# RMS-norm statistics by f32 additions and one ones-matmul, and the last tile's down projection piece by piece

## The edit

Eighteen pieces (the six of the first two tiles of F0, the six of the first two tiles of F1, the six of D that are woven into F1) get their statistics in another way: ScalarE squares the eight chunks in four instructions of two chunks, VectorE adds the eight chunks in seven f32 additions (the last rounds to bf16), and one ones-matmul sums over the partitions. The points at which statistics, sums and norms stand in the up and down steps are moved, the up half of a step uses three banks in place of two, and D's first piece per tile two in place of three. The last tile of F1 has four weight tiles of the down projection on chip and goes through them piece by piece, the last piece cut in two of 226 positions (`SEG`), with the final norm and the store of a segment woven into the steps of the next one; the last segment's final norm is shared by VectorE and GpSimd (the last block of the diff is GpSimd's), and its store is cut in five, two of them issued by ScalarE.

```diff
-        b["sq"] = [at(153440, "F1_sq0", [128, KC, PM], BF16), at(25920, "F1_sq1", [128, KC, PM], BF16)]
+        b["sq"] = [at(153440, "F1_sq0", [128, KC, PM], BF16), at(79168, "F1_sq1", [128, KC, PM], BF16)]
+        b["wd"] += [at(25920, "F1_wd2", [128, FCH, 256], BF16), at(207104, "F1_wd3", [128, FCH, 256], BF16)]
...
-D_UP = 36
-D_DN = {1: (6, 11, 12), 2: (16, 20, 21)}
+D_UP = 40
+D_SUM = 51
+D_ST = 58
+D_DN = {1: (4, 8, 8), 2: (13, 17, 17)}
+def fold(mi):
+    return mi < NM - 1
+SUM1, ST1 = 0, 7
+NORM0 = 7
+SQ2 = 8
+NORM1 = 15
+SUM2, ST2 = 23, 30
+NORM2 = 32
+UB = (4, 2, 3)
...
+SEG = ((0, 0, 456), (1, 456, 456), (2, 912, 226), (2, 1138, 226))
...
-    e.wait_ge(b["s_sq"], s + 1)
+    if fold(mi):
+        e.wait_ge(b["s_ch"], 7 * (s + 1))
+    else:
+        e.wait_ge(b["s_sq"], 4 * s + 4)
     if s:
         e.wait_ge(b["s_ln"], s)
     if li == 1:
         e.wait_ge(d_ln, min(3 * mi + 6, 9))
     sq = f_sq(li, mi, j)
+    if fold(mi):
+        e.matmul(bank[7][:, 0:n], lhsT=ones[:, :], rhs=sq[:, 0, 0:n], start=True, stop=True).then_inc(b["s_st"], 1)
+        return
...
-            if f == 1:
-                if mi:
-                    stats(mi - 1, 2)
-                elif li == 0:
-                    pe_A_stats2(e, NA - 1)
+            if f == 1 and li == 0 and mi == 0:
...
-                    if oc == KC + 4:
+                    if 3 * f + pi == D_ST:
...
-                if cu >= 2:
-                    e.wait_ge(b["s_am"], cu - 1)
+                if cu >= 3:
+                    e.wait_ge(b["s_am"], cu - 2)
+                if mi and f == 0 and pi == 0:
+                    e.wait_ge(b["s_ad"], 24 * mi - 2)
                 for c in range(KC):
-                    mm = e.matmul(bank[2 + cu % 2][:, 0:n], lhsT=w[:, c, (2 + q) * 128:(3 + q) * 128],
+                    mm = e.matmul(bank[UB[pi]][:, 0:n], lhsT=w[:, c, (2 + q) * 128:(3 + q) * 128],
                                   rhs=b["xn"][:, c, 1 + m0:1 + m0 + n], start=(c == 0), stop=(c == KC - 1))
                 mm.then_inc(b["s_up"], 1)
+                if mi and 3 * f + pi in (ST1, ST2):
+                    stats(mi - 1, 1 if 3 * f + pi == ST1 else 2)
...
+                    if fold(mi) and u - 24 * mi == 22:
+                        stats(mi, 0)
+                if not fold(mi) and og == 3 and j >= 1:
                     stats(mi, j - 1)
     if li == 1:
-        stats(NM - 1, 2)
+        pe_E(e)
+def pe_E(e):
+    b = FB[1]
+    def stats(t):
+        n = SEG[t][2]
+        sq = seg_sq(t)
+        if t:
+            e.wait_ge(e_ln, t)
+        else:
+            e.wait_ge(b["s_ln"], 6)
+        if t < 3:
+            e.wait_ge(e_ch, 7 * (t + 1))
+            e.matmul(bank[7][:, 0:n], lhsT=ones[:, :], rhs=sq[:, 0, :], start=True, stop=True).then_inc(e_st, 1)
+            return
+        e.wait_ge(e_ch, 26)
+        e.matmul(bank[7][:, 0:n], lhsT=ones[:, :], rhs=sq[:, 0, :], start=True, stop=False)
+        e.wait_ge(e_sq, 16)
+        e.matmul(bank[7][:, 0:n], lhsT=ones[:, :], rhs=sq[:, 6, :], start=False, stop=False)
+        e.wait_ge(e_sq, 17)
+        e.matmul(bank[7][:, 0:n], lhsT=ones[:, :], rhs=sq[:, 7, :], start=False, stop=True).then_inc(e_st, 1)
+    for t, (j, m0, n) in enumerate(SEG):
+        for oc in range(KC):
+            og, q = divmod(oc, 2)
+            u = 48 + 8 * t + oc
+            if t == 0 and q == 0:
+                if og < 2:
+                    e.wait_ge(b[f"s_wd{og}_in"], 16 * 5)
+                else:
+                    e.wait_ge(e_wd[og - 2], 16)
+            e.wait_ge(b["s_ad"], u - 2)
+            if u == 48:
+                e.wait_ge(b["s_am"], 3 * FCH * NM - 2)
+            for c in range(FCH):
+                if oc == 0:
+                    e.wait_ge(b["s_am"], 3 * (FCH * (NM - 1) + c) + j + 1)
+                mm = e.matmul(bank[DB[u % 3]][:, 0:n], lhsT=b["wd"][og][:, c, q * 128:(q + 1) * 128],
+                              rhs=b["a"][:, c, m0:m0 + n], start=(c == 0), stop=(c == FCH - 1))
+            mm.then_inc(b["s_dg"], 1)
+            if t and oc == 1:
+                stats(t - 1)
+    stats(3)
...
-        return bank[4 + oc % 3]
+        return bank[5 + oc % 2]
...
+                if mi:
+                    if U == ST1 + 1:
+                        fin(mi - 1, 1)
+                    if SQ2 <= U < SQ2 + 4:
+                        act_F_sq(e, li, mi - 1, 2, (U - SQ2,))
+                    if U == ST2 + 1:
                         fin(mi - 1, 2)
-                    elif li == 0:
-                        act_A_fin2(e, NA - 1)
                 if li == 1 and mi + 1 < NM:
-                    k = 3 * f + pi - D_UP - KC
-                    if 1 <= k <= 2:
-                        act_D_sq(e, 3 * mi + 3, 2 * k - 2)
-                        act_D_sq(e, 3 * mi + 3, 2 * k - 1)
-                    if k == 5:
+                    if D_UP + KC <= U < D_UP + KC + 2:
+                        k = U - D_UP - KC
+                        act_D_sq(e, 3 * mi + 3, 2 * k)
+                        act_D_sq(e, 3 * mi + 3, 2 * k + 1)
...
+def act_E(e):
+    b = FB[1]
+    def sq(t, c0, c1):
+        e.wait_ge(b["s_ad"], 48 + 8 * t + c1)
+        if c0 == 0:
+            if t >= 2:
+                e.wait_ge(e_st, t - 1)
+            else:
+                e.wait_ge(b["s_st"], 6)
+        e.activation(out=seg_sq(t)[:, c0:c1, :], in_=seg_x(t)[:, c0:c1, :], func=AF.Square).then_inc(e_sq, 1)
+    def fin(t):
+        n = SEG[t][2]
+        r = seg_rstd(t)
+        e.wait_ge(e_st, t + 1)
+        if t == 3:
+            e.wait_ge(e_nv, 8)
+        e.activation(out=r, in_=bank[7][:, 0:n], func=AF.Ln, scale=1.0 / D, bias=EPS).then_inc(e_ln, 1)
+        e.wait_ge(e_ln, t + 1)
+        e.activation(out=r, in_=r, func=AF.Exp, scale=-0.5).then_inc(e_rs, 1)
+    for t in range(4):
+        sq(t, 0, 2)
+        if t:
+            fin(t - 1)
+        sq(t, 2, 4)
+        sq(t, 4, 6)
+        if t < 3:
+            sq(t, 6, 8)
+        else:
+            sq(t, 6, 7)
+            sq(t, 7, 8)
+    fin(3)
+    for c0, c1 in ((5, 6), (6, 8)):
+        e.wait_ge(e_np, c1 - 5)
+        e.dma_start(out=seg_out(3, c0, c1), in_=seg_x(3)[:, c0:c1, :]).then_inc(e_out, 16)
...
+def dve_sum(e, acc, sq, i, sem):
+    last = i == 6
+    e.tensor_tensor(out=sq[:, 0, :] if last else acc, in0=sq[:, 0, :] if i == 0 else acc, in1=sq[:, i + 1, :], op=ALU.add
+                    ).then_inc(sem, 1)
+def dve_F_sum(e, li, mi, j, i):
+    b = FB[li]
+    s = 3 * mi + j
+    n = f_pieces(m_sz[mi])[j][1]
+    e.wait_ge(b["s_sq"], 4 * s + (i + 1) // 2 + 1)
+    if i:
+        e.wait_ge(b["s_ch"], 7 * s + i)
+    dve_sum(e, b["rstd"][j][:, 0:n], f_sq(li, mi, j), i, b["s_ch"])
...
-                st = 3 * f + pi - 2
-                if mi and 0 <= st < 24:
-                    dve_F_norm(e, li, mi - 1, st // 8, st % 8)
-                if li == 0 and mi == 0 and 4 <= st < 12:
-                    dve_A_norm2(e, NA - 1, (st - 4,))
+                U = 3 * f + pi
+                if mi:
+                    if SUM1 <= U < SUM1 + 7:
+                        dve_F_sum(e, li, mi - 1, 1, U - SUM1)
+                    if SUM2 <= U < SUM2 + 7:
+                        dve_F_sum(e, li, mi - 1, 2, U - SUM2)
+                    for j, u0 in enumerate((NORM0, NORM1, NORM2)):
+                        if u0 <= U < u0 + 8:
+                            dve_F_norm(e, li, mi - 1, j, U - u0)
+                if li == 0 and mi == 0 and 6 <= U < 14:
+                    dve_A_norm2(e, NA - 1, (U - 6,))
+                if li == 1 and mi + 1 < NM and D_SUM <= U < D_SUM + 7:
+                    dve_D_sum(e, 3 * mi + 3, U - D_SUM)
...
+                    if fold(mi):
+                        for i in {20: range(4), 21: range(4, 7)}.get(u - 24 * mi, ()):
+                            dve_F_sum(e, li, mi, 0, i)
...
+                            for i in ((), (0,), (1, 2), (3, 4, 5, 6))[o] if 0 <= o < 4 else ():
+                                dve_D_sum(e, 3 * mi + 3 + k, i)
...
+def dve_E(e):
+    b = FB[1]
+    def sums(t, ks):
+        for k in ks:
+            e.wait_ge(e_sq, 4 * t + (k + 1) // 2 + 1)
+            if k:
+                e.wait_ge(e_ch, 7 * t + k)
+            sq = seg_sq(t)
+            end = k == (6 if t < 3 else 4)
+            e.tensor_tensor(out=sq[:, 0, :] if end else seg_rstd(t), in0=sq[:, 0, :] if k == 0 else seg_rstd(t),
+                            in1=sq[:, k + 1, :], op=ALU.add).then_inc(e_ch, 1)
+    def norm(t, cs):
+        for c in cs:
+            if c == 0:
+                e.wait_ge(e_rs, t + 1)
+            e.scalar_tensor_tensor(out=seg_x(t)[:, c, :], in0=seg_x(t)[:, c, :], scalar=vcol(32 + c), in1=seg_rstd(t),
+                                   op0=ALU.mult, op1=ALU.mult).then_inc(e_nv, 1)
+    for t, (j, m0, n) in enumerate(SEG):
+        if t < 3:
+            e.wait_ge(b[f"s_x{j}_in"], 16 * (NM - 1))
+        for oc in range(KC):
+            u = 48 + 8 * t + oc
+            e.wait_ge(b["s_dg"], u + 1)
```

(89 more changed lines are left out.)

55 lines of the change are left out of this document (35 added, 20 removed).

## What the kernel has to compute

```python
def rmsnorm(x, w):
    y = x * lax.rsqrt(jnp.mean(x * x, axis=-1, keepdims=True) + EPS)
    return y * w

def conv_ffn(xn, w_up, conv_w, conv_b, w_down):   # w_up 1024 x 5632, w_down 2816 x 1024
    g, u = jnp.split(xn @ w_up, 2, axis=-1)
    g = dwconv3(g, conv_w) + conv_b
    return (jax.nn.silu(g) * u) @ w_down

for i in range(2):
    x = x + mixer_i(rmsnorm(x, norm_w[i, 0]))     # 0: gated convolution, 1: dilated attention
    x = x + conv_ffn(rmsnorm(x, norm_w[i, 1]), ...)
return rmsnorm(x, final_norm)
```

## The kernel as it stood

| | before |
|---|---|
| time, median of 3 runs | 3184.64 us (3181.49 to 3743.59) |
| profiled execution, span of the slowest core | 3178.1 us (cores 3172.3 to 3178.1) |
| TensorE matmul busy | 3095.3 us, 97%, 18776 matmuls |
| VectorE busy | 1803.9 us, 57%, 2745 instructions |
| ScalarE busy | 1167.5 us, 37%, 1742 instructions |
| share of the chain that ended last | TensorE 93%, VectorE 2% |
| granted TensorE clock, mean by core | 0.991 to 0.993 |

### Profiler output for the unedited kernel

The page is one execution under the profiler, slowest core; times in us unless marked ns, Lnnn a source line. Parts: engine busy times, 40 slices in busy tenths (PEclk is TensorE's granted clock), DMA queues, the critical chain, the costliest instruction groups (busy, mean ns, idle before and its releaser), DMA issues.

```text
span 3178.1 us, 53763 instructions; the slowest of 8 cores (3172.3 to 3178.1 us)
## 1 busy us (share of the span) xinstructions
PE 3095.3 (97%) x18776; PEld 1691.1 (53%) x18776; DVE 1803.9 (57%) x2745; ACT 1167.5 (37%) x1742; POOL 517.4 (16%) x712
## 2 busy tenths in 40 slices
PE   6999999999999999999999999978999999999997
PEld 3545454555455545556777777744555445545553
DVE  3676766661576167515575756567663476438632
ACT  2333333440443054303454545454441444134411
POOL 0000000000000000004666666670000000000000
PEclk9999999999999999999999999989999999999999
DMA  9252232654556446544010100143545485445422
GB/s 204 98 132 93 87 104 59 105 125 88 97 125 132 94 84 146 118 88 112 12 35 11 32 15 20 26 111 75 90 77 129 107 124 143 100 112 125 104 53 89
DMA packets 64371, 292.32 MB, mean 92 GB/s; under 512 B 10224, under 2 KB 39792, under 8 KB 44528
## 3 DMA queue, kind: packets, MB, share of 16 engines
q0 software_dynamic: 16224, 124.26, 24.5%
q1 hardware_dynamic: 46592, 147.74, 15.2%
q10 hardware_dynamic: 1296, 16.88, 1.4%
HBM read 329.93 MB, written 81.63 MB: 129 GB/s over the span
## 4 chain that ended last, share of the span: by engine, by line
PE 93%; DVE 2%; DMA 1%; issue 1%; ACT 1%; POOL 0%; another core or an unknown queue 0%; DVEq 0%; SPq 0%; ACTq 0%; POOLq 0%
PE bank L828 19%; PE bank L812 19%; PE bank L806 19%; PE bank L726 11%; PE bank L950 10%; PE bank L957 5%; PE bank L740 4%; PE bank L1002 2%; PE bank L978 2%; PE bank L897 2%; PE bank L757 1%; DMA F_w<-ffn_up 1%; DMA vecs_sb<-vecs 1%; PE bank L687 0%; PE bank L702 0%
## 5 line engine op out<-in xcount | busy, mean ns | idle before, releaser
L806 PE MATMUL bank<-F_xn,F_w 128*128 128x458 bf16 (+2 forms) x3168 | 677.8, 357 | 4.8 <-DMA F_w<-ffn_up 2.8
L812 PE MATMUL bank<-F_xn,F_w 128*128 128x456 bf16 (+2 forms) x3168 | 676.1, 357 | 4.1 <-DVE F_a L1452 4.0
L828 PE MATMUL bank<-F_a,F_wd 128*128 128x456 bf16 (+2 forms) x3168 | 614.0, 355 | 0.0
L806 PEld LDWEIGHTS bank<-F_xn,F_w 128*128 128x128 bf16 x3168 | 310.2, 98 | 308.2 <-issue 9.5
L812 PEld LDWEIGHTS bank<-F_xn,F_w 128*128 128x128 bf16 x3168 | 309.1, 98 | 308.5 <-issue 9.7
L828 PEld LDWEIGHTS bank<-F_a,F_wd 128*128 128x128 bf16 x3168 | 308.6, 97 | 300.3
L1169 ACT ACTIVATE F_t<-F_t 128x456 f32<-128x456 f32 (+2 forms) x396 | 230.6, 582 | 641.5 <-DVE F_t L1463 641.4
L1452 DVE TENSOR_TENSOR F_a<-bank,F_t 128x456 bf16<-128x456 f32 (+2 forms) x396 | 250.3, 632 | 270.1 <-ACT F_t L1169 268.6
L1503 DVE TENSOR_TENSOR F_x<-bank,F_x 128x456 f32<-128x456 f32 x144 | 91.0, 632 | 487.2 <-PE bank L828 487.2
L950 PE MATMUL bank<-C_hn,C_w 128*128 128x512 bf16 x1536 | 360.7, 379 | 2.3 <-DVE C_kt L1559 2.3
L726 PE MATMUL bank<-A_xn,A_wci 128*128 128x458 bf16 (+2 forms) x1728 | 343.4, 358 | 3.2 <-DVE A_xn L1366 2.8
(11 more groups left out here) (99 smaller groups left out, 2301.3 us busy)
## 6 DMA issues: line engine op xcount, KB each, us to landing
F_w<-ffn_up POOLq DMA_DIRECT2D x66, 1024.0 KB, 10.5
F_wd<-ffn_down POOLq DMA_DIRECT2D x24, 1408.0 KB, 12.2
F_x<-x_d SPq DMA_DIRECT2D x15, 1832.0 KB, 13.1
x_d<-A_x ACTq DMA_DIRECT2D x9, 1832.0 KB, 6.3
x_d<-F_x SPq DMA_DIRECT2D x9, 1832.0 KB, 11.2
A_x<-x_tiles SPq DMA_DIRECT2D x8, 1832.0 KB, 12.3
x_d<-D_xs SPq DMA_DIRECT2D x6, 1832.0 KB, 7.2
out<-F_x SPq DMA_DIRECT2D x6, 1832.0 KB, 6.7
```

What stands on the lines that cost most here:

```text
L806: mm = e.matmul(bank[cu % 2][:, 0:n + 2], lhsT=w[:, c, q * 128:(q + 1) * 128], rhs=b["xn"][:, c, m0:m0 + n + 2], start=(c == 0), stop=(c = ...
L812: mm = e.matmul(bank[2 + cu % 2][:, 0:n], lhsT=w[:, c, (2 + q) * 128:(3 + q) * 128], rhs=b["xn"][:, c, 1 + m0:1 + m0 + n], start=(c == 0), ...
L828: mm = e.matmul(bank[DB[u % 3]][:, 0:n], lhsT=b["wd"][wn % 2][:, c, q * 128:(q + 1) * 128], rhs=b["a"][:, c, m0:m0 + n], start=(c == 0), s ...
```

## On the chip

New time over old: 0.9945, so faster.

| | before | changed |
|---|---|---|
| time, median of 5 runs | 3184.64 us (lowest 3181.49) | 3162.17 us (3159.65 to 3168.72) |
| ratio of the comparable runs | | 0.9945, 95% interval 0.9934 to 0.9956 |
| profiled execution, slowest core | 3178.1 us | 3160.5 us |
| the eight cores' spans | 3172.3 to 3178.1, mean 3175.3 | 3146.7 to 3160.5, mean 3153.0 |
| matmuls, TensorE busy | 18776, 3095.3 us | 18808, 3071.3 us |

The change makes the kernel 0.55% faster; 1.3% was forecast, 3144 us with a range that ended at 3163. The interval of the ratio corresponds to 14 to 21 us. The medians lie 22.5 us apart, but two of the five runs of the kernel before were slow ones (3743.59 and 3779.78 us), and every ratio here leaves such runs out.

What follows compares the result with a forecast made beforehand. TensorE was taken to set the pace where the change acts, except at the end. From 3184.6 us, less 27, 14 and 3, plus 2 and 2, came 3144.6 us; likeliest 3144, range 3130 to 3163.

Steps and rivals of the forecast that it cites:

- Twenty folded pieces at 1.36 us, 27 us, all on TensorE's path: Eighteen folded pieces and the last tile's first two: seven fewer ones-matmuls each save 1.36 us of TensorE's path, 27 us together.
- The tail, 14 us less (22.4 to 8): After the last down-projection matmul: a 226-column last segment with squares made early leaves near 8 us for 22.4, 14 less.
- The computation after the last down-projection matmul: Kernel's end: 0.35 us addition, 0.4 square, 0.3 ones-matmul, 0.7 Ln and Exp, 1.8 for five passes.
- About 4 us for small stores: Kernel's end: the small stores were counted at about 4 us of the near 8 us left there.
- Waits that the new order can shorten, 3 us: TensorE's 4.0 us of waits before L812: new banks and order were counted to save 3 us.
- The additions fit into VectorE's free time in the up-projections, and cost 0.5 us on each of four pieces in the down-projections: About 140 VectorE additions, 88 us, fit into 28% free time in up-projections; layer 1's down-projections lose 2 us.
- The cost of splitting the last piece: Last down-projection piece: splitting doubles its 176 matmuls, each near the 97 ns of a weight load, costing 2 us.
- The rival, VectorE's queue holding TensorE's banks (3200 us): TensorE waits for banks freed late by VectorE; half of 88 us lands on its path: 3200 us; over 2% slower 0.02.

## Afterwards

### Why the prediction was wrong in size

The kernel was forecast at 3144 us and took 3162. The direction and the main mechanism were right: the change pays because it takes 144 ones-matmuls at 0.192 us, 27.6 us, off the engine that sets the pace. The down-projections show it whole (104.6 to 101.7 us in the first FFN, 120.8 to 114.5 in the second). Some of it was lost again to transfers and to a wait that the change itself brought, and the end of the kernel gained 8.0 us in place of 14. The forecast's terms, one by one:

1. *Twenty folded pieces at 1.36 us, 27 us, all on TensorE's path.* The price is right: with eight ones-matmuls put back for each of the eighteen pieces, ten pieces in undisturbed stages cost 1.35 us each. What failed is "all on TensorE's path". The other eight gave 3.0 us in place of 10.9, since TensorE waited there for weights or for the last addition. One of the twenty was also counted twice: the ones-matmuls of the last tile's second piece open the 22.4 us tail, which the next term replaced whole (1.4 us).

2. *The tail, 14 us less (22.4 to 8).* This is the step that failed by most: it fell by 8.0 us, to 14.5. The forecast had no term for what closes the kernel. GpSimd's closing drain takes 11.23 us, and three multiplications given to GpSimd at the very end put it there; it ended the kernel on six of eight cores. With GpSimd out of the last norm, and nothing else changed, the tail was 12.3 us (median). The other sizes were too small as well. The computation after the last down-projection matmul was counted at 3.6 us and took 5.5, 3.05 of it VectorE's five passes, counted at 1.8. "About 4 us for small stores" was 5.1 to 9.3 from the issue of the last one to its landing, and with the drain away the stores set those 12.3. On core 3 the five small stores came behind a 0.93 MB store that alone took 10.3. How the output was cut did matter to them: with the last tile's output stored in whole rows and chunks in place of segments of 226 columns, the last store landed after 10.9 us in place of 12.7 (means of the cores), but the drain hid that. Packets and number of stores changed together there, so their shares stay open, and whole chunks without GpSimd in the last norm were not run.

3. *Waits that the new order can shorten, 3 us.* The 4.0 us before the second half of the steps went away, and VectorE's waits before the first half grew from 2.1 us to 6.2, in seven places. Little or nothing was gained.

4. *The additions fit into VectorE's free time in the up-projections, and cost 0.5 us on each of four pieces in the down-projections.* It was the reverse. In the down-projections no ones-matmul waits for them. In the second FFN's first two up-projections the single ones-matmul of the attention-output piece stands one step too close behind the last addition: 1.8 us each time, more than the folding saves on these two pieces. With it one step later, the loads of x later and GpSimd out of the last norm, the wait is gone, and the first of these stages falls by 2.0 us. That VectorE had the room as a whole was right: 120 us of 160 busy in the last up-projection, and TensorE without a gap. The cost of splitting the last piece was smaller than forecast: 102.5 us for 704 matmuls, so about 98 ns for each of the 352 narrow ones against 192 for each of the 176 they replace, 0.7 us in all against 2.

5. *What no term had: the transfers.* The third piece's norm was moved to up steps 32 to 39, so its store ran into the first load of x and a load of up weights. Those weights took 20.3 us where 18.5 were free. TensorE waited 1.9 us in the first FFN's second tile and 2.6 in its third (slowest core), and after the longer wait it ran at half clock for 3.4 us. With the loads of x six steps later, and nothing else changed, these stages fell from 207.5 and 209.1 us to 205.3 and 205.0: 6.3 us, as large a loss as the tail's (4.3 and 5.0 us against two other traces with the loads unmoved). The cores also drifted apart (spans of 3146.7 to 3160.5 us against 3172.3 to 3178.1), and the slowest counts: the mean core gained 22.3 us and the slowest of the profiled run 17.6. Part of that spread is in the second FFN's second up-projection, 213.8 to 219.7 us, where weights wait beside an output store, and part in the stage with the attention, 831.4 to 835.9 us. Moving those stores was not tried, and both stages varied before the change too.

The pieces account for the shortfall of the mean core, 22.3 us gained where 40 were forecast: 6.0 us at the tail, 6.3 from the collision of transfers, 4.0 from the ones-matmul one step too early (twice), 3 of waits that did not shorten and 1.4 counted twice, less 2 that the down-projections did not lose and 1.3 of the split's cost. That is 17.4 of 17.7 us, and the closeness is in part chance, as untouched stages repeat only to 1 or 2 us.

With the loads moved, the ones-matmul one step later and GpSimd out of the last norm, the kernel took 3145.5 us. That this equals the forecast's 3144 is luck: the kernel before took 3177 to 3180 us in its three shortest runs of that measurement in place of 3181 to 3185, and the ratio was 0.9898, 1.0% less where 1.3% was forecast. The rival, VectorE's queue holding TensorE's banks (3200 us), did not come.

The Trainium skill bears on two of these. "GPSIMD Engine Reference", section "Specifications", says that GpSimd shares its SBUF interface with VectorE and that they contend when a VectorE instruction has two SBUF inputs. The last norm's passes have two, and the traces agree: on core 1 they took 0.45 us each alone and 0.44 to 0.85 us beside GpSimd. "VectorE: DVE Perf Modes", section "The DRAIN you can't avoid", has the drains of a kernel's preamble and postamble at about 12 ns on all engines. Here SyncE's closing one was 7 ns and GpSimd's 11.23 us, so the measurement decides.

### What to carry to other kernels

Moving work from the engine that sets the pace to one with room pays its full price only where nothing else ends a wait. When it moves a norm or a store in time, list the transfers that will then be under way together, and check that the tightest of them (here 1 MB of weights in 18.5 us) still lands in time. A single matmul that replaces eight must stand as far behind the last addition as the other engine lags. At the end of a kernel, look at which engine's closing drain comes last, not only at the last store: here three instructions on GpSimd saved VectorE nothing (3.05 us beside it, 3.01 alone) and made the tail some 2 us longer.

### What the hardware showed that was not expected

- GpSimd's closing drain took 11.23 us on every core when GpSimd had just computed, and 13.8 to 16.6 us when its last instruction was the issue of a weight load; VectorE's took 2.8 to 4.7 and ScalarE's 0.1 to 0.6.
- Three GpSimd multiplications beside five VectorE passes took as long as eight VectorE passes alone: 3.05 against 3.01 us.
- A wait in a stage at full clock was often, but not always, followed by 3.4 us at half clock, and its length alone does not tell when. In the third tile's up-projection of the first FFN waits of 1.98 to 2.89 us were followed by it on seven cores, and one of 2.62 us on the eighth was not; nor was one of 3.37 us in the kernel before, in the second FFN.
